# Layer one of a three-layer transformer kernel: attention and recurrence ticks issued two and two instead of one and one

## The chip, the cores and the metric

The kernel runs on one core of a Trainium2 chip. A core has five engines that each work through their own queue of instructions: TensorE (PE in the profile, with PEld for the loads of the stationary operand), VectorE (DVE), ScalarE (ACT), GpSimd (POOL) and SyncE (SP, which starts the transfers). They are kept in step by semaphores: an instruction may wait until a semaphore has reached a number, and may raise one when it is done. Matrix products land in PSUM banks, and everything else lies in SBUF. The metric is the time of one execution on the device, in microseconds (us).

## The reference, cut to what matters

A stack of two blocks in float32 on 512 tokens of width 1024. The first block is one hybrid layer: a sparse attention and a recurrence read the same projection, and their outputs are put side by side.

```python
def hybrid_layer(x, norm_g, w_in, ...):
    h = rms_norm(x, norm_g)
    (q, kc, vc, ks, vs, kw, vw, gl, g_nsa, rwkv_in, g_rwkv) = _split(h @ w_in, IN_SIZES)
    o_nsa  = nsa_mixer(q, kc, vc, ks, vs, kw, vw, gl, ...)     # compressed + selected + window softmax
    o_rwkv = rwkv7_mixer(rwkv_in, ...)                          # a state of 64x64 for each of 8 heads
    mix = concat([o_nsa * silu(g_nsa), o_rwkv * silu(g_rwkv)])
    return x + mix @ w_out

def rwkv7_step(state, inp):                                     # one token
    r, w, k, v, kk, a = inp
    sa = einsum('bhvk,bhk->bhv', state, -kk)
    state = state * w + sa[..., None] * (kk * a) + v[..., None] * k
    return state, einsum('bhvk,bhk->bhv', state, r)
```

With 512 tokens, eight blocks of 64 and the top eight of them selected, the selected attention sees all blocks, so selected and window attention are both causal softmax over all earlier tokens, with different keys and values. The second block (two layers: differential attention, gated linear attention, a convolutional feed-forward part) is not touched by the change.

## The kernel before, in words

The program is one block of five engine programs for layer one, a barrier, and another block for the two upper layers. Layer one first projects (weights of 512 KB a tile, loaded by SP, split in a high and a low part by DVE and POOL, and multiplied in three products by PE), and then lays two streams of work side by side:

- `Sparse`, the attention. Its list `order` has 101 entries: ropes, the compressed keys and values, the compressed softmax (`scores`, `softmax`, `turn`, `read`), then `unit` 0 to 66 and `mix` 0 to 3. There are 64 units: a unit is one head, one block of 128 queries and one of the two kinds (selected, window). The width of its scores is 128, 256, 384 or 512 keys, and it changes every four units. The units run through a pipeline. On PE, the tick `unit n` issues: for even n the scores of units n and n+1 (L904, PSUM banks 0 and 1; they wait until ACT has taken the exponentials of unit n-1 out of those banks, L958); the transposes of the probabilities of unit n-2 (L914, all in bank 2; they wait until ACT has copied the transposes of n-3 out, L952); the product of n-3 with the values (L924, all in bank 3; it waits until DVE has added the product of n-4 to the output, L1102). On DVE the same tick adds the causal mask and takes the row maxima of units n and n+1 (L1084, L1087, even n), and then adds the product of n-3 (L1102). On ACT it copies the transposes of n-2 (L952) and takes the exponentials of n (L958).
- `Recurrent`, the recurrence, in chunks of 64 tokens. Its list has 127 entries. The ones of this story are `pair` 8 to 15, `level` 0 to 25 (an inverse by doubling: on PE a product G, L1315, and, one entry later, the products Dz, L1326, and Dd, L1332; DVE adds them to z and w, L1619 and L1622, and masks the next operand, L1606), `pre` 0 to 7 (L1345), `gain` 0 to 3 (nothing on PE), and for each of eight chunks `as`, `u`, `ds`, `y`: `as` (L1233) multiplies the state, DVE adds to that (L1494, L1496), `u` (L1240) multiplies the sum, ACT copies (L1394), `ds` (L1249) multiplies again, DVE makes the new state from it, and `y` (L1258 to L1264) is the chunk's output.

A tick is one entry of such a list, on each engine that takes part in it. Each engine issues its parts of the two streams in one order, which a table of zeros (a tick of attention) and ones (a tick of the recurrence) gives: `weave` on PE and ACT, and `laid` on DVE and POOL, walk the same table. SP does not use it. The table is made by `spread(d, s)`, which lays d ones among s zeros as evenly as whole numbers let it. In `first_layer` the variable `second` is the table for everything after the projection, in three parts: up to `pair` 8 of the recurrence and `keys` of the attention; from there to the end of both streams (`tail`, after `y` of chunk 7), 78 ticks of the recurrence and 85 of the attention; and what the recurrence does last. In the middle part one tick of the recurrence follows each tick of attention, except at seven places where two ticks of attention stand together: `keys` and `lift`, `read` 0 and 1, units 10 and 11, 22 and 23, 34 and 35, 46 and 47, 58 and 59. On PE unit 24 follows 22 and 23 as well, since the entry between them, `level` 25, has nothing for PE.

After `y` of chunk 7 come the normalisation of the recurrence's output, the output products' operands and the barrier, and the upper layers start behind that.

Of the kernel before, what the change touches and what calls it, by code (L numbers as in the profile page):

```python
# [141 lines left out]
def spread(d, s):  # L142

    n = d + s
    return [(i + 1) * d // n > i * d // n for i in range(n)]


class Ring:
# [571 lines left out]
class Sparse:  # L720
# [12 lines left out]
    n = len(order)  # L733
# [372 lines left out]
class Recurrent:  # L1106
# [17 lines left out]
    tail = len(order)  # L1124
# [3 lines left out]
    n = len(order)  # L1128
# [497 lines left out]
class MemoryNorm:  # L1626
# [3 lines left out]
    n = 3  # L1630
# [83 lines left out]
class MemoryAgain:  # L1714
# [4 lines left out]
    n = 2  # L1719
# [52 lines left out]
class JoinedNorm:  # L1772
# [4 lines left out]
    n = KD + 2 + 4  # L1777
# [105 lines left out]
class Bias:  # L1883
# [4 lines left out]
    n = 6  # L1888
# [96 lines left out]
class MemoryKeys:  # L1985


    n = 2
# [50 lines left out]
class MemoryAttention:  # L2039
# [4 lines left out]
    n = 2 + 8 + 3 + 2  # L2044
# [151 lines left out]
class DiffAttention:  # L2196
# [18 lines left out]
    n = len(order)  # L2215
# [998 lines left out]
def second_layer(u, kt1, vt1):  # L3214
# [88 lines left out]
    plan += [1] * 3 + [0, 1] * 4 + [1] + [0]  # L3303
    plan += [1] * 6 + [0] + [1] * 2 + [1, 0] * 4
    plan += spread(6, 6) + [0, 1] * 2 + spread(14, 15)
    plan += [1] * 4 + [0, 1, 0, 1, 0, 1]
    plan += spread(9, 6) + spread(8, 6) + spread(16, 7) + spread(8, 7)
    plan += [1, 1, 0, 1, 1, 0, 0, 1, 1, 0, 0, 0] + [1] * 4
    plan += spread(21, 9) + spread(9, 5) + spread(3, 4) + [1] * 7 + [1, 0] * 4
    plan += [1, 0] * 4 + [1] * 4 + [0] + [1] * 2 + [0]  # L3310
    plan += [1] * (8 * FT - 10) + [1] * (2 * FT)
# [147 lines left out]
def first_layer(nc, st, k, a, col, cols, x, c, m):  # L3459
# [10 lines left out]
    n = ring.add(a["w_in1"])  # L3470
# [18 lines left out]
    sparse = Sparse(nc, k, m, D4, c.hi, c.lo, projected, (proj.s_eva, values))  # L3489
    recurrent = Recurrent(nc, k, m, c1, S, c.hi, c.lo, sparse, proj.s_evd, projected)  # L3490
# [6 lines left out]
    first = ([0] + [1] * 4) * recurrent.early  # L3497
    chunks, tail, keys = recurrent.early, recurrent.tail, sparse.order.index(("keys", 0, 0))
    split = recurrent.order.index(("pair", 8, 0))
    second = spread(split - chunks, keys) + spread(tail - split, sparse.n - keys) + [1] * (recurrent.last - tail)  # L3500

    with nc.Block() as block:

# [69 lines left out]
def build(nc, a, out):  # L3573
    with ExitStack() as st:
        m = Memory(nc, st, "all")
        k = dict(a)
        for n, shape in (("ident", [P, P]), ("causal", [P, P]), ("heads", [P, P])):
            k[n] = m.sb(n, shape)
        cols = m.sb("cols", [P, N_COLS])
        k["ones"], k["eps"] = m.sb("ones", [P, P]), m.sb("eps", [P, 4])  # L3580
        x = m.sb("x", [P, KD, T])
        kt1, vt1 = m.sb("kt1", [P, 2, MEM]), m.sb("vt1", [P, 2, MEM])

        def col(i, n=8):
            return cols[:, i:i + n]

        c = Common(nc, "b", shelf_start(nc))
        held = list(SPENT)
        SPENT.clear()
        m1 = LayerOneMemory(nc, c)  # L3590
        with ExitStack() as st1:
            base = first_layer(nc, st1, k, a, col, cols, x, c, m1)
        recycle_semaphores(nc)
        SPENT.extend(held)
        with ExitStack() as st1:
            upper_layers(nc, Memory(nc, st1, "b"), c, k, a, col, x, kt1, vt1, out, base)
# [158 lines left out]
```

## Time and profile before

| | |
|---|---|
| median of 3 runs | 1888.05 us (1883.38 to 1891.85) |
| the profiled execution | 1898.11 us, span 1896.3 us |
| mean granted clock of TensorE in it | 0.969 |
| PE busy over the span | 1794.5 us (95%) |
| DVE, ACT, POOL busy | 954.1, 539.5, 700.8 us |
| the middle part of the table, on PE | from about 280 to 515 us of the span |

The page gives busy times of the whole span. The table concerns an eighth of it, so the stretch is read by itself: the busy time of each engine between two points of time, the waits of PE inside it, and PE's own list of instructions with their starts. In that list a row is a run of like instructions with the start of the first; the distance from one row's start to the next is what the first of them took of PE's time, which is less than its duration in the row, since matmuls overlap. An idle time in brackets stands at the row that waited, with the instruction that released it.

### The profile page before, as it was taken

The numbers are of one execution on the slowest core, as the hardware profiler recorded it, in microseconds if no ns is written. First come the engines' busy times: TensorE is split into PE (matmuls) and PEld (weight loads), VectorE is DVE, ScalarE is ACT, GpSimd is POOL, SyncE is SP. The second block draws the span as 40 slices with busy tenths as digits, with TensorE's granted clock in tenths as the row PEclk, the third lists the DMA queues.
The fourth block names the chain that finished last, engine by engine and source line by source line (L and its number), as shares of the span: only waits on it lengthen the run. The fifth ranks groups of instructions, "written<-read, shape, count | busy, mean of one in ns | idle before, by whom it ended". The sixth has DMA issues, their size and how long they took to land.

```text
span 1896.3 us, 28347 instructions
## 1 busy us (share of the span) xinstructions
PE 1794.5 (95%) x11780; PEld 1438.1 (76%) x11780; DVE 954.1 (50%) x1638; ACT 539.5 (28%) x1088; POOL 700.8 (37%) x333
## 2 busy tenths in 40 slices
PE   8999988999879998979999999999999899999999
PEld 5678766877666676767788888887787688888887
DVE  6675147656643436665656553132444266565411
ACT  3111112334515335543422221014322332222100
POOL 4333101000142321224655555462323275555542
PEclk9999998998989999989999999998999899999999
DMA  4222120000131412112232332321221123323322
GB/s 168 78 87 97 26 87 3 3 2 2 35 105 53 137 61 74 62 56 87 93 95 94 100 100 91 99 89 50 67 67 56 52 95 100 95 94 100 100 91 76
DMA packets 43505, 143.54 MB, mean 76 GB/s; under 512 B 5305, under 2 KB 7115, under 8 KB 43250
## 3 DMA queue, kind: packets, MB, share of 16 engines
q1 hardware_dynamic: 43378, 141.73, 23.0%
q8 instruction: 94, 1.54, 0.3%
q14 instruction: 33, 0.27, 0.0%
HBM read 139.07 MB, written 4.08 MB: 75 GB/s over the span
## 4 chain that ended last, share of the span: by engine, by line
PE 62%; DVE 5%; ACT 3%; issue 1%; POOL 1%; DMA 0%; DVEq 0%; SPq 0%; ACTq 0%
PE b_p_bank L206 18%; PE b_p_bank L208 18%; PE b_p_bank L207 18%; POOL b_wlo L187 1%; PE b_p_bank L2141 1%; DVE l_sc L2442 1%; PE b_p_bank L2354 1%; PE b_p_bank L2117 1%; DVE l_mx L2448 1%; PE b_p_bank L2383 0%; PE b_p_bank L2821 0%; DVE b_whi L180 0%; PE b_p_bank L2128 0%; PE b_p_bank L2816 0%; PE b_p_bank L1868 0%
## 5 line engine op out<-in xcount | busy, mean ns | idle before, releaser
L187 POOL TENSOR_TENSOR b_wlo<-b_raw,b_whi 128x1024 fp32r<-128x1024 f32 x238 | 580.8, 2444 | 797.3 <-DVE b_whi L180 797.3
L206 PE MATMUL b_p_bank<-b_hi,b_whi 128*128 128x512 f32 x1008 | 409.1, 406 | 11.9 <-PEq L71 6.6
L180 DVE CAST b_whi<-b_raw 128x1024 fp32r<-128x1024 f32 x238 | 186.2, 790 | 445.5 <-PE b_p_bank L208 377.6
L208 PE MATMUL b_p_bank<-b_hi,b_wlo 128*128 128x512 f32 x1008 | 396.3, 393 | 0.0
L207 PE MATMUL b_p_bank<-b_lo,b_whi 128*128 128x512 f32 x1008 | 395.9, 393 | 0.0
L206 PEld LDWEIGHTS b_p_bank<-b_hi,b_whi 128*128 128x128 f32 x1008 | 191.5, 190 | 60.1 <-issue 17.9
L208 PEld LDWEIGHTS b_p_bank<-b_hi,b_wlo 128*128 128x128 f32 x1008 | 191.2, 190 | 41.3
L207 PEld LDWEIGHTS b_p_bank<-b_lo,b_whi 128*128 128x128 f32 x1008 | 191.6, 190 | 40.6 <-issue 3.4
L207 PE MATMUL b_p_bank<-f_mlo,b_whi 128*128 128x512 f32 x352 | 136.9, 389 | 0.0
L208 PE MATMUL b_p_bank<-f_mhi,b_wlo 128*128 128x512 f32 x352 | 136.9, 389 | 0.0
L206 PE MATMUL b_p_bank<-f_mhi,b_whi 128*128 128x512 f32 x352 | 136.9, 389 | 0.0
L206 PE MATMUL l_p_bank<-b_hi,b_whi 128*128 128x512 f32 x240 | 100.4, 419 | 0.2 <-POOL b_wlo L187 0.2
L618 ACT ACTIVATE f_cv<-b_p_bank,b_taps 128x512 f32<-128x512 f32 x88 | 63.7, 774 | 109.9 <-DVE b_p_bank L566 109.9
L207 PE MATMUL l_p_bank<-b_lo,b_whi 128*128 128x512 f32 x240 | 94.1, 392 | 0.0
L208 PE MATMUL l_p_bank<-b_hi,b_wlo 128*128 128x512 f32 x240 | 94.1, 392 | 0.0
L624 ACT ACTIVATE f_sg<-f_cv 128x512 f32<-128x512 f32 x44 | 27.8, 633 | 192.1 <-DVE f_cv L576 192.1
L795 POOL TENSOR_TENSOR b_lo<-l1c_ct,b_hi 128x512 fp32r<-128x512 f32 x4 | 5.0, 1271 | 208.8 <-ACT b_hi L964 208.8
L642 POOL TENSOR_TENSOR f_mlo<-f_m,f_mhi 128x512 fp32r<-128x512 f32 x44 | 56.7, 1288 | 56.9 <-ACT f_mhi L627 56.9
L207 PEld LDWEIGHTS b_p_bank<-f_mlo,b_whi 128*128 128x128 f32 x352 | 66.1, 188 | 13.8
L208 PEld LDWEIGHTS b_p_bank<-f_mhi,b_wlo 128*128 128x128 f32 x352 | 66.1, 188 | 13.7
L206 PEld LDWEIGHTS b_p_bank<-f_mhi,b_whi 128*128 128x128 f32 x352 | 66.1, 188 | 13.7
L571 DVE SCALAR_TENSOR_TENSOR f_cv<-b_p_bank,b_taps,f_cv 128x511 f32<-128x511 f32 x88 | 62.5, 750 | 13.5 <-ACT f_cv L618 13.5
(459 smaller groups left out, 3028.9 us busy)
## 6 DMA issues: line engine op xcount, KB each, us to landing
b_raw<-in_w_up SPq DMA_DIRECT2D x88, 512.0 KB, 3.6
b_raw<-in_w_down SPq DMA_DIRECT2D x44, 512.0 KB, 3.6
b_raw<-in_w_in SPq DMA_DIRECT2D x32, 512.0 KB, 3.7
b_raw<-in_w_out SPq DMA_DIRECT2D x24, 512.0 KB, 3.7
b_raw<-in_w_gla SPq DMA_DIRECT2D x22, 512.0 KB, 3.6
b_raw<-in_w_diff SPq DMA_DIRECT2D x20, 512.0 KB, 3.6
b_raw<-in_w_mem SPq DMA_DIRECT2D x8, 512.0 KB, 4.1
all_x<-in_x SPq DMA_DIRECT2D x8, 256.0 KB, 5.2
```

The lines of the kernel that those rows point to most:

```text
L180: self.nc.vector.tensor_copy(self.hi[:, n % SLOTS, :], self.raw[:, n % RAWS, :]).then_inc(self.s_hi, 1)
L187: self.nc.gpsimd.tensor_tensor(self.lo[:, n % SLOTS, :], self.raw[:, n % RAWS, :], self.hi[:, n % SLOTS, :].bitcast(F32), ALU.subtract).th ...
L206: nc.tensor.matmul(acc, lhsT=left[0], rhs=right[0], start=first, stop=False)
L207: nc.tensor.matmul(acc, lhsT=left[0], rhs=right[1], start=False, stop=False)
L208: return nc.tensor.matmul(acc, lhsT=left[1], rhs=right[0], start=False, stop=last)
L571: nc.vector.scalar_tensor_tensor(out=self.cv[:, b, 1:T], in0=acc[b][:, 0:T - 1], scalar=tap(4 * b + 1), in1=self.cv[:, b, 1:T], op0=ALU.mu ...
L618: nc.scalar.activation(self.cv[:, b, :], acc[b][:, :], ACT.Identity, scale=self.taps[:, j, 4 * b + 2:4 * b + 3], bias=self.taps[:, j, 4 * ...
L624: nc.scalar.activation(self.sg[:, :], self.cv[:, 1, :], ACT.Silu).then_inc(self.s_sg, 1)
L642: self.nc.gpsimd.tensor_tensor(self.m_lo[:, j - 1, :], self.m[:, :], self.m_hi[:, j - 1, :].bitcast(F32), ALU.subtract).then_inc(self.s_ml, 1)
L2117: mm = nc.tensor.matmul(self.b_s[half][:, 0:MEM], lhsT=self.q[rows, p, t * P:t * P + P], rhs=self.kt[rows, p, :], start=True, stop=True)
L2141: mm = nc.tensor.matmul(self.b_o[:, HD * half:HD * half + HD], lhsT=self.pt[:, u % 2, c:c + P], rhs=self.vm[:, j, HD * h:HD * h + HD], sta ...
L2354: mm = nc.tensor.matmul(self.b_s[q][:, 0:self.width(t)], lhsT=self.qk[rows, h % 3, 0, t * P:t * P + P], rhs=self.qk[rows, h % 3, 1, 0:self ...
```

## The change

The middle part of the table is made by a new function `paired`, which spreads half as many entries and takes each of them twice.

```diff
+def paired(d, s):
+
+    plan, left = [], [s, d]
+    for what in spread((d + 1) // 2, (s + 1) // 2):
+        n = min(2, left[what])
+        left[what] -= n
+        plan += [what] * n
+    return plan
...
-    second = spread(split - chunks, keys) + spread(tail - split, sparse.n - keys) + [1] * (recurrent.last - tail)
+    second = spread(split - chunks, keys) + paired(tail - split, sparse.n - keys) + [1] * (recurrent.last - tail)
```

The 78 ticks of the recurrence become 39 twos, and the 85 of attention 42 twos and a one. Where there are more twos of attention than of the recurrence, two twos stand together, at four places: `keys`, `lift`, `values`, `scores` at the start, units 6 to 9, 28 to 31 and 50 to 53. No instruction is added or taken away; the new function stands ahead of everything, so the lines of the kernel after are ten higher (L904 is L914 there, L914 is L924, L924 is L934).

On PE at units 12 and 13, among the levels, the order before is this (scores, transposes, products with the values, and G, Dz, Dd of a level):

```order
L904 MATMUL l_p_bank<-l1c_ct 128x512 x2
L914 MATMUL l_p_bank<-all_ident,l1n_pr 128x128 x3
L924 MATMUL l_p_bank<-l1c_vt,l1n_apt 128x64 x3
L1315 MATMUL l_p_bank<-l1z_z,l1a_mb 64x64 x16
L1326 MATMUL l_p_bank<-l1g_g,l1r_rt 64x64 x16
L1332 MATMUL l_p_bank<-l1r_rt,l1g_g 64x64 x16
L914 MATMUL l_p_bank<-all_ident,l1n_pr 128x128 x3
L924 MATMUL l_p_bank<-l1c_vt,l1n_apt 128x64 x3
L1315 MATMUL l_p_bank<-l1z_z,l1a_mb 64x64 x16
```

After, the same place on PE, with the lines ten higher:

```order
L914 MATMUL l_p_bank<-l1c_ct 128x512 x2
L924 MATMUL l_p_bank<-all_ident,l1n_pr 128x128 x3
L934 MATMUL l_p_bank<-l1c_vt,l1n_apt 128x64 x3
L924 MATMUL l_p_bank<-all_ident,l1n_pr 128x128 x3
L934 MATMUL l_p_bank<-l1c_vt,l1n_apt 128x64 x3
L1325 MATMUL l_p_bank<-l1z_z,l1a_mb 64x64 x16
L1336 MATMUL l_p_bank<-l1g_g,l1r_rt 64x64 x16
L1342 MATMUL l_p_bank<-l1r_rt,l1g_g 64x64 x16
L1325 MATMUL l_p_bank<-l1z_z,l1a_mb 64x64 x16
```

The transposes and the value product of unit 13's tick have moved ahead of the level that stood between them and those of unit 12's tick; they use the same two PSUM banks as those, and two levels follow one another.

On PE in the chunks, before, between `as` (the product into `l1a_s`'s bank) and `u` (the product with `l1d_rhs`):

```order
L1233 MATMUL l_p_bank<-l1a_s,l1r_rt 64x64 x8
L904 MATMUL l_p_bank<-l1c_ct 128x384 x2
L914 MATMUL l_p_bank<-all_ident,l1n_pr 128x128 x3
L924 MATMUL l_p_bank<-l1c_vt,l1n_apt 128x64 x2
L1240 MATMUL l_p_bank<-l1d_rhs,l1r_rt 64x64 x8
L914 MATMUL l_p_bank<-all_ident,l1n_pr 128x128 x3
L924 MATMUL l_p_bank<-l1c_vt,l1n_apt 128x64 x3
L1249 MATMUL l_p_bank<-l1d_u,l1r_rt 64x64 x8
```

After, the same chunk on PE:

```order
L1243 MATMUL l_p_bank<-l1a_s,l1r_rt 64x64 x8
L1250 MATMUL l_p_bank<-l1d_rhs,l1r_rt 64x64 x8
L914 MATMUL l_p_bank<-l1c_ct 128x512 x2
L924 MATMUL l_p_bank<-all_ident,l1n_pr 128x128 x3
L934 MATMUL l_p_bank<-l1c_vt,l1n_apt 128x64 x3
L924 MATMUL l_p_bank<-all_ident,l1n_pr 128x128 x3
L934 MATMUL l_p_bank<-l1c_vt,l1n_apt 128x64 x3
L1259 MATMUL l_p_bank<-l1d_u,l1r_rt 64x64 x8
```

The `u` now follows the `as` whose sum on DVE it reads with nothing between them, and the attention that stood there has moved behind it; `ds` and `y` stand together in the same way.

## Rows read from the trace of the kernel before

**Rows 1.** The page's first part: busy time, share of the span and instructions by engine.

```profile
PE 1794.5 (95%) x11780; PEld 1438.1 (76%) x11780; DVE 954.1 (50%) x1638; ACT 539.5 (28%) x1088; POOL 700.8 (37%) x333
```

**Rows 2.** Stretches: width, each engine's busy us, then granted clock, DMA share, GB/s.

```profile
280.00:306.00 26.00, 17.49 (x274) 12.41 (x272) 25.41 (x40) 3.42 (x5) 5.69 (x4) 0.93 0.01 2
314.00:399.00 85.00, 78.86 (x1842) 69.99 (x1840) 50.48 (x131) 28.77 (x78) 0.00 (x0) 1.00 0.01 3
402.00:410.00 8.00, 7.59 (x82) 6.04 (x80) 3.73 (x11) 2.48 (x9) 0.00 (x0) 0.57 0.01 2
433.00:450.00 17.00, 16.40 (x136) 12.45 (x137) 8.83 (x31) 6.76 (x21) 0.00 (x0) 0.51 0.01 2
450.00:515.00 65.00, 62.86 (x944) 51.30 (x943) 43.41 (x142) 33.11 (x93) 3.78 (x3) 1.00 0.04 10
```

**Rows 3.** PE's waits, 314 to 515 us: releaser, total us, times, longest us.

```profile
PE l_p_bank L1326 <- DVE l1z_z L1619: 2.9, 6, 0.6
PE l_p_bank L1332 <- DVE l1r_rt L1622: 2.3, 3, 1.1
PE l_p_bank L904 <- ACT l1n_pr L958: 2.3, 5, 1.1
PE l_p_bank L914 <- ACT l1n_apt L952: 1.1, 4, 0.4
PE l_p_bank L924 <- DVE l1o_o L1102: 1.0, 4, 0.4
```

**Rows 4.** PE's instructions at two single ticks: start, duration, line, operation, count, idle before.

```profile
340.51 0.56 PE L924 MATMUL l_p_bank<-l1c_vt,l1n_apt 128*128 128x64 f32 x4
340.99 1.15 PE L1315 MATMUL l_p_bank<-l1z_z,l1a_mb 64*64 64x64 f32 x32
342.71 1.15 PE L1326 MATMUL l_p_bank<-l1g_g,l1r_rt 64*64 64x64 f32 x32 [0.56 <-DVE l1z_z L1619]
...
345.48 1.15 PE L1315 MATMUL l_p_bank<-l1z_z,l1a_mb 64*64 64x64 f32 x32
346.67 1.15 PE L1326 MATMUL l_p_bank<-l1g_g,l1r_rt 64*64 64x64 f32 x32
```

**Rows 5.** PE at units 10 and 11, which stand together.

```profile
349.91 0.56 PE L924 MATMUL l_p_bank<-l1c_vt,l1n_apt 128*128 128x64 f32 x4
350.75 0.52 PE L914 MATMUL l_p_bank<-all_ident,l1n_pr 128*128 128x128 f32 x3 [0.28 <-ACT l1n_apt L952]
351.40 0.85 PE L924 MATMUL l_p_bank<-l1c_vt,l1n_apt 128*128 128x64 f32 x6
352.18 1.15 PE L1315 MATMUL l_p_bank<-l1z_z,l1a_mb 64*64 64x64 f32 x32
```

**Rows 6.** PE at a stretch without waits, full clock.

```profile
416.51 0.78 PE L924 MATMUL l_p_bank<-l1c_vt,l1n_apt 128*128 128x64 f32 x6
417.22 1.15 PE L1345 MATMUL l_p_bank<-l1n_vtok,l1r_rt 64*64 64x64 f32 x32
418.30 0.55 PE L914 MATMUL l_p_bank<-all_ident,l1n_pr 128*128 128x128 f32 x3
418.68 0.78 PE L924 MATMUL l_p_bank<-l1c_vt,l1n_apt 128*128 128x64 f32 x6
```

**Rows 7.** PE at `as` of a late chunk, and what follows it.

```profile
501.42 0.68 PE L1233 MATMUL l_p_bank<-l1a_s,l1r_rt 64*64 64x64 f32 x16
502.03 0.66 PE L914 MATMUL l_p_bank<-all_ident,l1n_pr 128*128 128x128 f32 x4
```

**Rows 8.** DVE in the same chunk: the sum that `u` reads.

```profile
502.15 0.42 DVE L1496 TENSOR_TENSOR l1d_rhs<-l_p_bank,l1a_av 128x256 f32<-128x256 f32 x1
```

**Rows 9.** PE: scores of units 22 and 24, with two unit ticks between.

```profile
399.25 0.70 PE L904 MATMUL l_p_bank<-l1c_ct 64*128 64x256 f32 x4
402.53 1.64 PE L904 MATMUL l_p_bank<-l1c_ct 64*128 64x384 f32 x4 [0.41 <-ACT l1n_pr L958]
```

## The prediction

> **What bounds the kernel now.** I read the page first: TensorE is busy for 95% of the span [rows 1], so what counts is what adds to its queue or leaves it idle. The table orders only the part from about 280 to 515 us, so next come the stretches in it. From 314 to 399 (levels beside units) PE is busy 78.86 of 85.00 us at full clock, DVE 50.48; from 450 to 515 (chunks beside units) 62.86 of 65.00 [rows 2]. So PE sets the pace here too and has 6.14 and 2.14 us of idle time. There are two exceptions. From 280 to 306 DVE is busy 25.41 of 26.00 and PE only 17.49: the start (pairs, ropes, compressed softmax) is DVE's. And from 402 to 410 and 433 to 450 PE is busy throughout, but at granted clocks of 0.57 and 0.51: its lower level, 1.2 GHz. What ends this part goes straight into the normalisation, the barrier and the PE-bound upper layers, so a microsecond there is one in the total.
>
> Third view, PE's waits [rows 3]: the levels' products wait for DVE's additions (2.9 us in six waits and 2.3 in three), the scores for the exponentials (2.3 in five), and, four times each, transposes for ACT's copy and value products for DVE's sum. Fourth view, PE's own list, shows what each wait costs by the distance of starts.
>
> **The change part by part.** No instruction is added; each effect is a wait that comes or goes, or a clock that changes.
>
> (a) *Two unit ticks back to back.* The second tick's transposes need bank 2, which ACT must first copy out, and its value products need bank 3, which DVE must first add; alone, a level lies between. Before has this at units 10 and 11: from the first value product (349.91) to the level behind (352.18) are 2.27 us [rows 5]. The content without waits is that product at this width, 0.48 (340.51 to 340.99) [rows 4], three transposes, 0.38, and six value products, 0.71 (418.30 to 418.68, 416.51 to 417.22) [rows 6]: 1.57. So a pair costs 0.70. Before has five such pairs; their eight listed idle times sum to 1.1 + 1.0 = 2.1 us, 0.42 a pair [rows 3], less than the starts say, because the group behind a wait starts late too: the transposes at 350.75 take 0.65 to the next start, not 0.38 [rows 5]. I take 0.65, near the row that shows a whole pair. After has 32 pairs of units; one is bound by the exponentials (c) and one at the end has little left, so 30 − 5 = 25 more: 25 × 0.65 = **+16.3**. Bounds: 0.1 a pair, if ACT's copy is always there in time (+2.5), and 0.8, if DVE's maxima of the next two units always stand ahead of its sum (+20).
>
> (b) *`u` right behind `as`.* `u` reads a sum that DVE makes from `as`. Before, unit work lies between. `as` starts at 501.42 and the next group at 502.03, 0.61 later [rows 7]; DVE's sum starts at 502.15 and ends at 502.57 [rows 8], 1.15 behind the start of `as`. With 0.05 for the signal, an estimate, `u` comes 0.6 later than PE could issue it, and nothing else is in PE's queue: eight chunks, **+4.8**. It can hardly be less; if DVE is late with an attention sum ahead, 1.0 each, +8. `ds` is safe: two unit ticks lie ahead of it and cover ACT's copy.
>
> (c) *Fours.* In three of them (units 6 to 9, 28 to 31, 50 to 53) the scores of the third unit wait until both exponentials of the first two have freed banks 0 and 1. Before shows this once, at units 22 to 24: 399.25 to 402.53 is 3.28 us [rows 9]. The idle time listed there is 0.41, after a pair's own waits; with the late start of the group behind it, as in (a), 0.7. Units 6 and 7 are of that width: 0.7. At units 28 and 29, 512 wide, the mask, the maxima and the exponentials are longer: I take 1.2, near the longest such wait, 1.1 [rows 3]. At 50 and 51, 128 wide, nothing. **+1.9** (0 to +4).
>
> (d) The `mix` behind the last value product waits for its DVE sum: **+0.5**.
>
> (e) *Levels.* Dz of a single level comes 1.72 us after G behind a tick with scores (340.99 to 342.71, idle 0.56), since DVE is still at the mask and maxima, and 1.19 behind one without (345.48 to 346.67) [rows 4]; without waits a block of that kind takes 1.08 (417.22 to 418.30) [rows 6]. In twos, the first level has a whole extra unit tick ahead of it, and between Dz of the one and Dz of the next lie Dd and G, some 2.1 us, against DVE's two additions. The waits of Dz and Dd sum to 5.2 us [rows 3]; I leave 0.4: **−4.8**. The other end: DVE's additions for two levels back to back do not keep up, and nothing is won (0).
>
> (f) *Scores behind exponentials.* In twos, four groups lie between a unit pair's scores and the next, of which two levels alone are over 6 us; so of the 2.3 us of such waits [rows 3] 0.3 stay: **−2.0** (−2.3 to 0).
>
> (g) *The start.* DVE has 0.59 us to spare in 26 [rows 2], so its order hardly matters as long as it never waits. Two ropes now stand right behind the softmax and a `turn`, for whose PE and ACT parts DVE then waits; PE's idle time, 8.5 us, hides none of that. I put two waits at about a sum's latency, 0.6 each less a little: **+1.0** (0 to +2.5).
>
> (h) *The clock.* At half clock PE's work takes twice as long: 7.59 × 0.43 = 3.3 and 16.40 × 0.49 = 8.0 us [rows 2], of which I take off about 0.9 for waits that full clock would bring out: 10.4 us that before loses. I expect the same in after: 0. But a wait that falls in such a stretch is hidden by the slower work ahead of it: about four pairs × 0.4 = **−1.5**.
>
> ACT and POOL take the same order, but ACT is busy 28.77 of 85.00 us and POOL not at all there [rows 2]; SP does not use the table.
>
> Sum: 16.3 + 4.8 + 1.9 + 0.5 − 4.8 − 2.0 + 1.0 − 1.5 = **+16.2**. The sum is made on the profiled execution, 1898.11, which would become 1914; that one lay 10 us above the median of the runs, 1888.05. The added waits do not depend on that, so 1888 + 16 = **1904 us**.
>
> **Rivals.** *R1, the dips go: not slower.* The half-clock stretches follow places where PE waited, one of up to 1.1 us [rows 3]. (e) and (f) take the longest of these away; the pair waits are shorter, if more. If both stretches run at full clock, 10.4 us come back: 16 − 10.4 = +6, 1894. For it: 314 to 399 held 1.00 with 6.14 us idle in short pieces. Against: `gain` ticks, which have nothing on PE, now stand together with `as` behind, right where the second dip begins.
>
> *R2, half clock holds longer: slower still.* In the chunks PE would now idle in every pair and at every `u`. If the chunks run some 30 us longer at half clock, that is 30 × 0.5 = 15 us: 16 + 15 = +31, 1919. For it: the two dips of before lie just at and before this part. Against: 450 to 515 held 1.00. The Trainium skill (TensorE: Matmul & The Clock Gate, section "A second HAM failure mode: psum-queue depth-cycling") describes TensorE idling briefly between matmul groups while it cycles through PSUM banks, often enough that its clock swings between the two levels. That is the shape of (a) here. The stretch from 314 to 399 does not agree: it idles 7% in short pieces at a granted clock of 1.00 [rows 2]; so this stays a rival.
>
> *R3, faster.* If the pair waits sit at their lower bound, since ACT and DVE come less interleaved, (a) falls by 25 × 0.55 = 13.8; with R1's clock: 16 − 13.8 − 10.4 = −8, 1880. For it: DVE has 40% to spare among the levels. Against: all five pairs of before waited, with the same banks. From 0.3 a pair on, with the dips gone, the change would be no loss.
>
> **How the numbers follow.** The forecast 0.55, R1 0.18, R2 0.19, R3 0.08. The forecast's own range is 1897 to 1911 (a pair at 0.4 to 0.8, (e) from −5 to −2). The range that holds 8 in 10 takes in most of R1 and the near half of R2: 1889 to 1920. With 0.5% (9.4 us) as what a measurement of this kernel can tell, slower begins at 1897.5: nearly all of the forecast and R2 lie above, 0.68; R1, the forecast's low edge and half of R3 are within, 0.26; faster 0.06.
>
> **What would show it.** (a) In the profile after, the transposes of the second unit tick carry an idle time that ends with ACT's copy and the value products one that ends with DVE's sum, in about 30 places, 10 to 20 us by starts. (b) `u` shows an idle time of 0.5 us or so, eight times, released by L1506 there (L1496 before). (c) The scores of units 8 and 30 wait for exponentials. (e) The levels' waits for DVE are nearly gone. (h) Two stretches near 0.5 in granted clock, of some 25 us together. The prediction is wrong if the pairs wait less than 0.3 each, if the levels' second Dz waits in every pair, or if the stretches at half clock are gone or last twice as long.

## The result, and the profile after

The kernel after took 1914.08 us (median of four runs, 1912.50 to 1916.89) against 1887.50 before (1883.38 to 1891.85): a ratio of 1.0136, 95% interval 1.0113 to 1.0160, so 21 to 30 us slower. The forecast was 1904, with a range of 1889 to 1920. The direction and the range hold; the loss was forecast at 16 and is about 26.

The profiled executions lie closer together, 1898.11 and 1912.50: the one of before was slow among its own runs. Where the 14.4 us between them arise is read from PE's starts at five places. The lost time is one minus the granted clock, summed over the stretch: 2 us at half clock count as 1.

| stretch on PE | before, us | after, us | lost to half clock, before | after |
|---|---|---|---|---|
| 200 us to the first scores of unit 0 | 106.1 | 110.4 | 6.8 | 11.9 |
| from there to the last Dd | 92.0 | 94.6 | 3.4 | 3.4 |
| from there to `as` 0 | 38.5 | 38.8 | 5.1 | 3.2 |
| from there to the end of `y` 7 | 78.2 | 86.5 | 6.8 | 10.5 |
| from there to the upper layers' first product | 21.1 | 21.8 | 5.2 | 7.8 |
| the upper layers | 1360.4 | 1358.6 | 30.6 | 31.4 |

Of the profile after, these are the page's first part and the stretches (columns as in [rows 2]):

```profile
PE 1798.4 (94%) x11780; PEld 1443.5 (76%) x11780; DVE 955.9 (50%) x1638; ACT 538.5 (28%) x1088; POOL 700.0 (37%) x333
```

```profile
268.00:285.00 17.00, 15.53 (x152) 13.46 (x154) 6.78 (x13) 3.07 (x4) 0.00 (x0) 0.60 0.00 1
314.00:399.00 85.00, 79.39 (x1839) 70.45 (x1839) 51.05 (x130) 29.02 (x79) 0.00 (x0) 0.98 0.01 3
402.00:410.00 8.00, 5.64 (x79) 4.22 (x79) 5.02 (x18) 3.56 (x12) 0.00 (x0) 1.00 0.00 0
433.00:450.00 17.00, 13.64 (x96) 9.69 (x93) 11.25 (x40) 8.12 (x25) 0.00 (x0) 0.63 0.00 1
450.00:515.00 65.00, 58.12 (x769) 46.69 (x768) 35.99 (x123) 28.10 (x84) 0.00 (x0) 0.89 0.01 2
480.00:495.00 15.00, 12.98 (x132) 10.00 (x132) 8.19 (x30) 4.82 (x17) 0.00 (x0) 0.66 0.01 2
```

The work is the same, and the busy time of every engine nearly so. The clock is not: the stretch of 402 to 410, at 0.57 in [rows 2], is at full clock, but there are new ones at the lower level, 268 to 285 at the start and 480 to 495 in the chunks; in the profile before both of those stand at 1.00.

PE's waits in the profile after, 314 to 532 us (columns as in [rows 3]):

```profile
PE l_p_bank L924 <- ACT l1n_apt L962: 6.4, 20, 1.3
PE l_p_bank L934 <- DVE l1o_o L1112: 6.1, 15, 0.5
PE l_p_bank L1250 <- DVE l1d_rhs L1506: 5.4, 8, 1.7
PE l_p_bank L914 <- ACT l1n_pr L968: 1.7, 4, 0.7
PE l_p_bank L1342 <- DVE l1r_rt L1632: 1.1, 1, 1.1
```

The two lines that the pairs of units were to cost have grown from four waits each to 20 and 15, `u` has its eight, and of the levels' waits for DVE's additions one is left. PE's own list at units 10 and 11 answers [rows 5] row for row:

```profile
348.61 0.56 PE L934 MATMUL l_p_bank<-l1c_vt,l1n_apt 128*128 128x64 f32 x4
349.45 0.52 PE L924 MATMUL l_p_bank<-all_ident,l1n_pr 128*128 128x128 f32 x3 [0.28 <-ACT l1n_apt L962]
350.10 0.85 PE L934 MATMUL l_p_bank<-l1c_vt,l1n_apt 128*128 128x64 f32 x6
350.88 1.15 PE L1325 MATMUL l_p_bank<-l1z_z,l1a_mb 64*64 64x64 f32 x32
352.09 1.15 PE L1336 MATMUL l_p_bank<-l1g_g,l1r_rt 64*64 64x64 f32 x32
...
353.97 1.13 PE L1325 MATMUL l_p_bank<-l1z_z,l1a_mb 64*64 64x64 f32 x32
354.91 1.13 PE L1336 MATMUL l_p_bank<-l1g_g,l1r_rt 64*64 64x64 f32 x32
```

From 348.61 to 350.88 are 2.27 us, to the hundredth what the pair took before. The second level of the two takes 0.94 from G to Dz (353.97 to 354.91), the first 1.21. And in the chunks `u` stands 1.21 us behind `as` (458.12 to 459.33), forecast 1.15 and 0.05 for the signal; the sum ends at 459.27, and `u` starts 0.06 later:

```profile
458.12 0.68 PE L1243 MATMUL l_p_bank<-l1a_s,l1r_rt 64*64 64x64 f32 x16
459.33 0.68 PE L1250 MATMUL l_p_bank<-l1d_rhs,l1r_rt 64*64 64x64 f32 x16 [0.53 <-DVE l1d_rhs L1506]
```

```profile
458.85 0.42 DVE L1506 TENSOR_TENSOR l1d_rhs<-l_p_bank,l1a_av 128x256 f32<-128x256 f32 x1
```

The two fours among the units, at the scores of units 8 and 30, wait where the forecast had it:

```profile
338.10 0.92 PE L914 MATMUL l_p_bank<-l1c_ct 64*128 64x384 f32 x4 [0.41 <-ACT l1n_pr L968]
```

```profile
421.65 1.13 PE L914 MATMUL l_p_bank<-l1c_ct 64*128 64x512 f32 x4 [0.72 <-ACT l1n_pr L968]
```

### The profile page after: what moved, and what is told of

Its sections match the earlier page's. It is cut to its first block, busy times and chain, and to the rows that moved or that the text cites. A ratio compares the mean times of both kernels' runs of the same rounds, so it can differ in the third digit from the quotient of the medians.

```text
span 1910.7 us, 28347 instructions
## 1 busy us (share of the span) xinstructions
PE 1798.4 (94%) x11780; PEld 1443.5 (76%) x11780; DVE 955.9 (50%) x1638; ACT 538.5 (28%) x1088; POOL 700.0 (37%) x333
## 4 chain that ended last, share of the span: by engine, by line
PE 62%; DVE 4%; ACT 2%; issue 1%; POOL 1%; DMA 0%; DVEq 0%; SPq 0%; ACTq 0%
PE b_p_bank L216 19%; PE b_p_bank L218 18%; PE b_p_bank L217 18%; PE b_p_bank L2151 1%; POOL b_wlo L197 1%; DVE l_sc L2452 1%; PE b_p_bank L2127 1%; PE b_p_bank L2364 1%; DVE l_mx L2458 1%; PE b_p_bank L2393 0%; DMA memin_x<-in_mem 0%; PE b_p_bank L2831 0%; PE b_p_bank L2138 0%; PE b_p_bank L2826 0%; PE b_p_bank L2813 0%
## 5 line engine op out<-in xcount | busy, mean ns | idle before, releaser
L217 PEld LDWEIGHTS b_p_bank<-f_mlo,b_whi 128*128 128x128 f32 x352 | 66.1, 188 | 13.7
```

Source lines behind the costliest of these rows:

```text
L217: nc.tensor.matmul(acc, lhsT=left[0], rhs=right[1], start=False, stop=False)
```

## The experiments

Two questions were open: which part of the table costs what, and whether the ten microseconds that the sum lacks are waits or clock. Where a part of the table is changed, this helper makes it, from `spread` and `paired` by entries:

```diff
+def mixed(d, s):
+    one, two = spread(d, s), paired(d, s)
+    return one[:a] + two[a:b] + one[b:]      # a, b: see each run
...
-    second = ... + paired(tail - split, sparse.n - keys) + ...
+    second = ... + mixed(tail - split, sparse.n - keys) + ...
```

**The kernel before, again** (no edit).

> The kernel before, unchanged, timed and profiled a second time. The change measured +26.6 us by medians, but the two profiled executions lie only 14.4 us apart, since the one of before (1898.11) was 10 us above its median. Theory W (waits alone): TensorE's clock is the same in every execution, the half-clock stretches at 402 to 410 and 433 to 450 us are there again, and the 10 us were lost elsewhere. Rival C (clock): which stretches run at half clock differs from one execution to the next; a profile of an execution near 1887 us shows one or both of them gone or shorter, by some 20 us at half clock together. Time by both: 1883 to 1892 us.

Measured: 1885.94 us, ratio 0.9992 (0.9973 to 1.0012). The profiled execution took 1894.58, and in it the stretch of 402 to 410 runs at full clock, while 433 to 450 does not:

```profile
402.00:410.00 8.00, 7.89 (x129) 6.40 (x129) 6.25 (x18) 3.21 (x10) 0.00 (x0) 1.00 0.01 2
433.00:450.00 17.00, 16.77 (x172) 13.22 (x171) 8.38 (x31) 6.46 (x19) 0.00 (x0) 0.59 0.01 2
```

So one of the two stretches comes and goes with the execution, as rival C has it, though the profile fell on one of the kernel's longer executions and not near 1887 us. More shows it: over 84 executions of the kernel before, in this run and beside the others, time and mean granted clock go together (correlation −0.91): 1881 to 1887 us go with 0.975 to 0.976, and about 1897.6 us with 0.969 to 0.970. The slope is 1.56 us for each 0.001 of mean clock. With it a kernel's difference from the mean of these executions (1889.5 us at 0.9738) is split in a part that goes with the clock and a rest, which is read as waits.

This split is an estimate, for three reasons. Beyond 0.969 it is an extrapolation, and the kernel after lies at 0.9632. Read off the granted clock alone, 0.001 of the span is 1.9 us, by which the clock's part of the first row would be 20 and its rest 5. And the mean clock is that of the whole span: the upper layers, which no table here touches, lost between 24.4 and 31.4 us to half clock in the fourteen profiles, so a kernel's part by the clock need not arise where the kernel was changed.

| kernel | mean us | mean clock | difference | by the clock | rest |
|---|---|---|---|---|---|
| after | 1914.4 | 0.9632 | +24.9 | +16.5 | +8.4 |
| start in twos | 1896.9 | 0.9703 | +7.4 | +5 | +2 |
| levels in twos | 1889.7 | 0.9733 | +0.2 | +1 | −1 |
| pre and gain in twos | 1888.0 | 0.9758 | −1.5 | −3 | +2 |
| chunks in twos | 1904.6 | 0.9692 | +15.1 | +7 | +8 |
| after, first six entries as before | 1909.8 | 0.9660 | +20.3 | +12 | +8 |
| after, as and u apart | 1900.2 | 0.9694 | +10.7 | +7 | +4 |
| after, filler behind as | 1908.2 | 0.9694 | +18.7 | +7 | +12 |

**The start alone** (a, b = 0, 26).

> Only the start of the table (keys to read 1, the first 26 entries) in twos, the rest as before. By the forecast's term (g) +1 us (0 to 2.5). By the profile after, where the first scores of unit 0 came 4.3 us later than in the profile before (310.44 against 306.13), about +4 us; Theory W says that these are DVE waiting for a rope's or turn's product that now stands right ahead of it, so DVE's waits in 280 to 306 grow by about 4 us. Rival C says that it comes from the stretch of 270 to 285 us at half clock that the profile after has and the profile before has not: then the granted clock there is 0.5 here too.

Measured: 1897.40 us, ratio 1.0037 (1.0018 to 1.0056): 3 to 11 us. The stretch at half clock is there, by the first row below; so rival C holds, and the forecast's +1 is near the size of the rest.

**The first six entries as before, the others in twos** (`one[:6] + two[6:]`).

> The kernel after, with only the first six entries of the table laid as before (so keys, lift, values and scores 0 do not stand together any more; a pair of the recurrence lies between each). Theory F (the four at the start is what the start costs): PE does not wait 1.6 us for ScalarE's lift there, the half-clock stretch of 270 to 285 us does not come, and 5 to 7 us come back: about 1908. Rival D (the cost is DVE's, in the ropes and turns that follow): the first scores come as late as in after, and less than 2 us come back: 1912 to 1915.

Measured: 1909.85 us, ratio 1.0106 (1.0086 to 1.0126), by medians 4 less than after; the two intervals overlap in part. The row of 268 to 285 us, of the start alone and then of this kernel:

```profile
268.00:285.00 17.00, 16.24 (x163) 14.74 (x164) 6.96 (x14) 2.52 (x4) 0.00 (x0) 0.60 0.00 1
```

```profile
268.00:285.00 17.00, 14.60 (x190) 11.10 (x184) 12.23 (x23) 3.11 (x4) 1.27 (x1) 0.90 0.00 1
```

0.60 and 0.90: theory F. The other profiles agree: in all five with the four at the start the row is at 0.60 to 0.62, in the nine without it at 0.90 or 1.00. Up to the first scores this kernel loses 6.8 us to the clock, as before; but from the last Dd to `as` 0 it loses 6.6 where after loses 3.2, so not all that was saved stayed saved. What PE did before the clock fell is one row of the profile after, a wait for ScalarE's lift between products that now stand side by side (before, the wait at this place was 0.60 us; that this wait by itself brings the stretch was not tried):

```profile
269.47 1.82 PE L852 MATMUL l_p_bank<-l1d_w,l1d_hid 128*31 128x64 f32 x32 [1.62 <-ACT l1d_hid L950]
```

**The levels alone** (a, b = 26, 76).

> Only the levels (from unit 0 to level 25 and pre 1) in twos. By the forecast's terms: twelve pairs of units of which two were there before, 10 x 0.65 = +6.5, the four at units 6 to 9 +0.7, levels -4.8, scores behind exponentials -0.4: +2 us. By the profile after, first scores to last level 94.56 against 92.04: +2.5. Theory W: +2 to +3. Rival C: if the half-clock stretch at 402 to 410, right behind the levels, goes with this edit, 3.4 us less, so 0 or below.

Measured: 1889.75 us, ratio 1.0007 (0.9991 to 1.0023). No difference to be told; theory W lies within the interval. Its profile, read from the first scores to the last Dd, has theory W's number: 94.3 us against 92.0, with 3.4 us lost to the clock in both. Whether the stretch at 402 goes can't be read from this, since it comes and goes in before too.

**Pre and gain alone** (a, b = 76, 98).

> Only the ticks of pre and gain (entries 76 to 97: units 26 to 37) in twos, the rest as before. By the forecast's terms 5 new pairs x 0.65 = 3.2, the four at units 28 to 31 +1.2, waits of before that go -1: +3 us. By the two profiles, with half-clock time taken off, the stretch from the last level to as 0 took 35.6 us after and 33.5 before: +2. Theory W: +2 to +3, half-clock time as in before. Rival C (idle PE brings half clock): PE is idle 2 us more here, the half-clock stretch that begins near 430 us begins earlier or lasts longer, and the cost is +5 or more.

Measured: 1887.72 us, ratio 0.9991 (0.9978 to 1.0004). A miss for both: not slower. The waits grew (rest +2), but its mean clock was higher than before's (0.9758 against 0.9738), so more idle time here did not bring more half clock.

**The chunks alone** (`one[:98] + two[98:]`).

> Only the chunks (from as 0 to y 7, the last 65 entries) in twos. By the forecast's terms: twelve new pairs of units 12 x 0.65 = +7.8, u behind as +4.8 to 6, mix +0.5, scores behind exponentials -1: +12 us. By the two profiles, as 0 to y 7 took 86.3 us after and 77.9 before: +8.4. Theory W: +12, with half-clock stretches as in before. Rival C: the stretch of 482 to 493 us at half clock that only the profile after has appears here and adds 5 us: +17.

Measured: 1905.03 us, ratio 1.0080 (1.0058 to 1.0102): 11 to 19 us, between the two expectations. This is most of the change's loss, half of it by the clock as the slope has it. The four parts sum to 0.37 + 0.07 − 0.09 + 0.80 = 1.15%, against 1.36% for the whole.

**As and u apart** (the chunks laid as, unit, u, unit, ds, y, unit, unit).

```diff
+    return two[:98] + [1, 0, 1, 0, 1, 1, 0, 0] * 7 + [1, 0, 1, 0, 0, 1, 0, 1, 0]
```

> The kernel after, with each chunk laid as: as, a unit, u, a unit, ds, y, two units. So u never stands right behind as, and 8 pairs of units stand together in the chunks instead of 15. Theory W (waits alone): u's eight waits go (5.4 us of listed idle, 5.9 by starts), and 7 pairs at 0.5 to 0.67, 3.5 to 4.7: -9.5 to -10.5 us against after, 1904. Rival C (clock): the second half-clock stretch in the chunks, 482 to 493 us in the profile after, goes as well: -14 us or more, 1900, and the mean granted clock rises from 0.963 by 0.002 or more.

Measured: 1900.36 us, ratio 1.0055 (1.0040 to 1.0071), 13.7 us under after; clock 0.969. Rival C's number, but not its split: by the slope 9 of the 14 us are the clock and 5 waits, where C had about 4 and 10. The waits that went away took half-clock time with them: in its profile the chunks took 73.9 us instead of 86.5, with 2.4 us lost to the clock instead of 10.5.

**Filler behind as.** All waits and the order stay; PE is only kept busy in one of them.

```diff
                 mm.then_inc(self.s_as, 1)
+                for j in range(4):
+                    for rows in HALVES:
+                        nc.tensor.matmul(b[1][rows, CH * j + 256:CH * j + CH + 256], lhsT=m.rt[rows, RT_KK + j, n * CH:n * CH + CH],
+                                         rhs=m.s[rows, n % 2, j, :], start=True, stop=True)
```

> The kernel after, with eight products more behind each as, the same as those of as but into a part of a PSUM bank that nobody reads: PE is busy with them while u waits for DVE's sum. All waits and the order stay. Each filler takes about 0.51 us, u's wait 0.53 to 0.6, so by the waits alone the time stays: -0 to +1 us, 1914. Rival C (PE's idling is what brings half clock): the second half-clock stretch of the chunks, 482 to 493, goes or gets shorter, and the time falls by 2 to 5 us with the granted clock up by 0.001 to 0.003, though PE does more work.

Measured: 1907.59 us, ratio 1.0098 (1.0078 to 1.0118), 6.5 us under after by medians; the mean granted clock is 0.967 to 0.970 in five executions against 0.963 to 0.964 in four of after. PE at one chunk, and the stretch in question:

```profile
473.35 0.68 PE L1243 MATMUL l_p_bank<-l1a_s,l1r_rt 64*64 64x64 f32 x16
473.87 0.63 PE L1248 MATMUL l_p_bank<-l1a_s,l1r_rt 64*64 64x64 f32 x16
474.56 0.62 PE L1254 MATMUL l_p_bank<-l1d_rhs,l1r_rt 64*64 64x64 f32 x14
```

```profile
480.00:495.00 15.00, 12.53 (x188) 9.53 (x183) 10.77 (x41) 6.83 (x25) 0.00 (x0) 1.00 0.00 1
```

`u` starts 1.21 us behind `as` as in after (473.35 to 474.56), with no idle time between, and the stretch is at 1.00, not 0.66. The chunks took 81.0 us instead of 86.5, with 2.0 us lost to the clock instead of 10.5; the profile of after with both fillers, below, which has this filler too, lost 1.7 there. So in the chunks PE did more work in less time, and the second stretch at half clock came from PE's idling at `u`, not from the order as such. For the whole program this is less sure. The intervals of the two ratios overlap (1.0113 to 1.0118). And of the 4.8 us between the two profiled executions only 1.0 lie ahead of the upper layers, since the start and the part before `as` 0 lost more to the clock than in after (13.7 and 6.6 us against 11.9 and 3.2); the other 3.8 lie in the upper layers, where half clock took 24.4 us instead of 31.4 and no filler stands. In the Trainium skill (TensorE: Matmul & The Clock Gate, section "A second HAM failure mode: psum-queue depth-cycling") short idle times between matmul groups that cycle through banks make the clock swing between its levels; this run agrees in the chunks, where the stretch went once the idle times at `u` were filled, with the reserve that the levels idle in short pieces as well and stay at 1.00 before and 0.98 after.

**Filler in the gain ticks, before and after.**

```diff
+            if what == "gain":
+                for c in range(4):
+                    for rows in HALVES:
+                        nc.tensor.matmul(b[2][rows, CH * c:CH * c + CH], lhsT=m.ktok[rows, 3, c, :], rhs=m.vtok[rows, 3, c, :],
+                                         start=True, stop=True)
```

> The kernel before, with eight products more in each of the four gain ticks, which have nothing on PE (into a PSUM bank that nobody reads then; about 0.54 us each, 2.2 us of work). Before, PE waits 1.07 us for the exponentials there and the half-clock stretch of 433 to 450 us begins right behind. Theory W (waits alone): PE gets work that nobody needs, 0 to +1 us. Rival C (PE's idling is what brings half clock): the stretch of 433 to 450 goes or halves, the mean granted clock rises from about 0.974 by 0.002 to 0.004, and the time falls by 3 to 6 us: 1884 to 1887.

> The kernel after with both fillers: eight products more behind each as, and eight in each gain tick. With the first filler alone it was 1907.6 us at a granted clock of 0.969, and the half-clock stretch near 440 us was still there. Theory W: 1907 to 1909. Rival C: the stretch near 440 goes too, the clock comes to 0.972 or more, and the time falls to 1902 to 1904.

Measured: before with it 1887.23 us, ratio 0.9990 (0.9974 to 1.0006); after with both fillers 1907.00, ratio 1.0095 (1.0077 to 1.0114), the same as with one. In the first the stretch of 433 to 450 us is at full clock and the mean clock rose to 0.976, as rival C says:

```profile
433.00:450.00 17.00, 15.74 (x237) 12.25 (x236) 11.80 (x41) 9.28 (x29) 0.00 (x0) 1.00 0.01 3
```

But its time can't be told from before's, and the second is a miss: near 440 its profile shows full clock too, yet the mean clock stayed at 0.970. From the last Dd to the end of `y` 7 its profile lost 5.1 us to the clock instead of the 8.6 with one filler, but 7.5 instead of 6.3 from there to the upper layers, and 30.0 instead of 24.4 in them; 268 to 285 is at 0.60 still. What was saved in one place was lost in another, the most of it in the upper layers; why is open.

**The gains spread.** No filler; each gain behind two pre.

```diff
-    order += [("pre", n, 0) for n in range(8)] + [("gain", i, 0) for i in range(4)]
+    order += [(w, n, 0) for i in range(4) for w, n in (("pre", 2 * i), ("pre", 2 * i + 1), ("gain", i))]
```

> The kernel before without any filler, but with the four gain ticks laid one behind every second pre instead of all four behind the last, so that PE never has several ticks of attention in a row without the recurrence between. By the waits alone the two waits of 1.07 and 0.35 us near 430 us go, and four pairs of units stand together where there were four before: -1 to +1 us. Rival C: as no long idle time stands before the chunks, the stretch of 433 to 450 us goes or gets shorter: -3 to -6 us, 1884 to 1887, faster than both kernels.

Measured: 1887.03 us, ratio 0.9987 (0.9973 to 1.0001), clock 0.976; 433 to 450 us at 0.77. The direction of rival C, at the edge of what can be told. The scores' waits for exponentials did not go: 2.8 us in six places, 2.3 in five before [rows 3].

**DVE's additions first.** The gains spread, and on DVE alone the additions of levels 4 to 25 ahead of the attention tick that stood before them, with its mask and maxima.

```diff
+            early = list(second)
+            at = split - chunks + keys + 26
+            for i in range(at, at + 46):
+                if early[i:i + 2] == [0, 1]:
+                    early[i:i + 2] = [1, None]
+            early = [0 if w is None else w for w in early]
-            laid(second, one, two)
+            laid(early, one, two)
```

> The kernel before with the four gain ticks laid among pre, as in the run before, and, on DVE alone, each level's additions laid ahead of the attention tick that stood ahead of them, so that they do not queue behind the causal mask and the maxima. On PE nothing moves. Theory W: the waits of Dz and Dd for DVE among the levels, 3.9 us by the starts in the profile before, go, and the exponentials come about 1 us later, which the next scores have time for: -3 to -5 us against the kernel with the gains spread, -5 to -7 against before, 1882 to 1885. Rival: the maxima, now behind the additions, make the scores wait for the exponentials, and nothing is won: 1886 to 1889.

Measured: 1872.55 us, ratio 0.9915 (0.9891 to 0.9938): 12 to 21 us under before, more than twice what was expected, and faster than both kernels. PE's list among the levels (a unit tick in between is left out), and two stretches:

```profile
319.47 1.15 PE L1315 MATMUL l_p_bank<-l1z_z,l1a_mb 64*64 64x64 f32 x32
320.45 1.10 PE L1326 MATMUL l_p_bank<-l1g_g,l1r_rt 64*64 64x64 f32 x32
...
323.59 1.15 PE L1315 MATMUL l_p_bank<-l1z_z,l1a_mb 64*64 64x64 f32 x32
324.57 1.10 PE L1326 MATMUL l_p_bank<-l1g_g,l1r_rt 64*64 64x64 f32 x32
```

```profile
402.00:410.00 8.00, 8.00 (x111) 6.70 (x109) 5.17 (x17) 4.34 (x10) 0.00 (x0) 1.00 0.01 2
433.00:450.00 17.00, 16.74 (x237) 13.97 (x235) 10.81 (x38) 8.77 (x24) 0.00 (x0) 1.00 0.01 2
```

At full clock every Dz stands 0.98 us behind its G, where before it was 1.19 or 1.72 [rows 4]. From the first scores to the last Dd are 81.0 us, 91.8 with the gains spread alone, and no half clock stands from there to the end of `y` 7. By the slope above 7 of the 17 us go with the clock (0.9785) and 9 are waits, of about the size that the levels alone became shorter. The scores' waits for exponentials stay at 2.8 us in all, as with the gains spread alone, so the rival did not come.

## Why the forecast was right, and where it was not

The direction and the range stood, and the prices of a single pair and of `u` did, but not the sum: the waits came to half of what was forecast for them, and the clock, put at nothing, cost about as much as the whole forecast. That the total came near is in part luck.

(a) *Pairs of units.* The step held in mechanism, and at units 10 and 11 in price: a wait for ACT's copy, one for DVE's sum, 0.70 for the pair of 2.27 us. Its sum was too large. Over all intervals at full clock, each against the same group where it does not wait, transposes and the value products ahead of them lose 15.4 us after and 4.0 before: +11.4, where 16.3 was forecast. Two pairs that fall wholly in half-clock stretches lose 0.2 and 0.3; a pair of which both units are 512 wide costs 0.13 (four groups in 2.97 us, of which 2.84 is content), and no listed wait stands in it. Taking the mean of five pairs for all 25 was too much.

(b) *u behind as.* Forecast +4.8: seven times 0.60, and the last, with DVE late, 1.75: about 6. Held.

(c) *Fours* came at units 8 and 30, as forecast: 0.41 and 0.72 us of idle time, 0.55 and 0.87 by starts, so 1.4 against 1.9. (f) shares their line of the waits, scores behind exponentials: 2.3 us in five places before, 1.7 in four after. What the fours leave of it is 0.6, at the `gain` ticks, against 0.3 forecast. (d) The mix waits 0.38, 0.55 by starts; forecast 0.5.

(e) *Levels.* Forecast −4.8, measured −6.3 at full clock: G to Dz from 2.7 us above 1.19 each to 1.7 below, G to Dd from +1.2 to −0.2, the second G right behind the first level's Dd −1.1, the value product ahead of G +0.6. The mis-sized term is the base. The forecast took a block without waits at 1.08, from a block that attention's transposes follow [rows 6], and took off listed idle times alone. But the run with DVE's additions first shows 0.98 from G to Dz, and the second level of a two 0.93 to 0.94, so the 1.19 of [rows 4], where no idle time is listed, held some 0.2 of waiting.

(g) *Start.* Forecast +1; the rest of the start alone is +2, within its bounds. But the stretch at half clock that the four at the start brings was not foreseen.

(h) *The clock.* This is the step that failed: "I expect the same in after: 0". By the slope, about 16 of the 25 us between the means go with the clock, and up to 20 by the granted clock alone. Two sources are shown by runs: the four at the start (268 to 285 at 0.60, 0.90 without it) and the idle time at `u` (480 to 495 at 0.66, 1.00 with the filler). The 2.6 us more that are lost behind `y` 7 were not looked into. R2 had the mechanism and its sign, but put one long stretch in the chunks; there were two new ones, one of them at the start. The stretch at 402 to 410, which R1 had going with the change, comes and goes in the kernel before as well. The forecast's fit is thus two errors of opposite sign: waits by all intervals at full clock 7.8 us (21.0 against 13.2), by the slope 8.4, forecast 17.7 without the 1.5 that half clock was to hide; clock some 16, forecast 0. The price of half clock was also a little high: the same groups take 1.7 to 1.8 times as long there (Dz to Dd 1.71 against 0.95), not twice.

And the sum was made on an execution with both stretches of before. That the added waits "do not depend on that" is so for the waits. But the median execution of before lost less to half clock than the profiled one, so against it the clock's loss counts in full: 14.4 us between the profiles, 26 between the medians.

## What to carry to other kernels

Two ticks of a pipeline with single PSUM banks back to back cost a full handshake with the engine that empties the bank (0.70 us here), unless the groups are long enough to cover it (0.13 at the widest units); a dependent product right behind its source costs the other engine's whole turn (0.60 us at `u`). Price such waits from one place in the trace where they already stand, but by width, and add what the new idle time does to the clock; compare kernels at their granted clocks, stage by stage, since half clock also comes and goes where nothing was changed. Before moving work on the busy engine, look at what its short waits wait for: moving DVE's additions ahead of work that nobody waited for yet, together with spreading the gains, brought 17 us.

## What the runs showed that had not been expected

- The mean granted clock of one and the same kernel varies between executions (0.969 to 0.976 over 84), and its time with it: 1.56 us for each 0.001.
- PE made busy with products that nobody reads shortened the chunks, from 86.5 to 81.0 us with 8 × 0.52 us of added work. The program's median fell from 1914.1 to 1907.6 us, but in the profiles most of that lies in the upper layers.
- What follows a product of the recurrence starts earlier when it is of the recurrence too: Dd to the next G takes 0.93 us where Dd to transposes or scores takes 1.06; likewise 0.51 from `ds` to `y`, 0.61 from `ds` to transposes. Why was not tried.
